# Row groups for the input products, a ring of five experts with a written out first round, and a new order of VectorE's work in the sample stage

## The diff under test

It has three parts. Sample stage: within the 16 steps n of a sequence, the states of the sequence before come after step 2, turns, fractions and trig at 3, 3 and 5, the scans at 13 and after 15, the first addition of rope sums at 10, the second ahead of the second scan. Input products: the four masked copies are one plain copy, and each product reads its 32 rows of it. Experts: the ring has five slots in turn, the order of loads is 0 to 31, the first round is written out without loops and reads its index columns in place, and SyncE waits for the scatters in place of GpSimd; later rounds are loops of four experts without prefetch. The core of the diff:

```diff
-RING = 4
-STEPS = 4
+RING = 5
+AGAIN = 4
...
-        DVE_AT = {"states": -1, "tail": (1, 2, 5, 7, 9, 14), "fractions": 0, "rope 0": 4, "copy rope 1": 4, "scan inputs": 8,
-                  "scan 0": 10, "scan 1": 11, "scale": 12, "copy rope 0": 12, "rope 1": 13}
-        ACT_AT = {"turns": 0, "trig": 2, "exp": 8, "rope 0": 3, "rope 1": 11, "rsqrt 1": 1, "rsqrt 0": 9}
+        DVE_AT = {"states": 2, "tail": (1, 2, 5, 7, 9, 14), "fractions": 3, "rope 0": 4, "copy rope 1": 4, "add rope 0": 10,
+                  "scan inputs": 11, "scan 0": 13, "scan 1": 15, "scale": 12, "copy rope 0": 12, "rope 1": 13}
+        ACT_AT = {"turns": 3, "trig": 5, "exp": 8, "rope 0": 1, "rope 1": 11, "rsqrt 1": 1, "rsqrt 0": 11}
...
-            if t is not None:
-                ve_states(ve, t)
             for n in range(16):
...
+                if n == DVE_AT["states"] and t is not None:
+                    ve_states(ve, t)
...
-                if n == 7:
+                if n == DVE_AT["add rope 0"]:
                     add_rope(0)
...
-                if n == DVE_AT["scan 1"]:
-                    scan(1)
...
                 if n == 15:
                     add_rope(1)
+                if n == DVE_AT["scan 1"]:
+                    scan(1)
...
-            return [f"bu{2 * (4 * m + j) + a}" for j in range(4) for a in range(2)]
+            return [f"bu{2 * (4 * m + j) + a}" for a in range(2) for j in range(4)]
...
-                    bd = bd4[n % 2][:, n // 2]
+                    rows = slice(32 * (n % 4), 32 * (n % 4) + 32)
...
-                    filled(pe.matmul(b[:, 0:T], bd[:, m * P:(m + 1) * P], uT[:, m * T:(m + 1) * T],
+                    filled(pe.matmul(b[:, 0:T], bd[n // 4][rows, m * P:(m + 1) * P], uT[rows, m * T:(m + 1) * T],
...
-                for j in range(4):
-                    ins = ve.tensor_scalar(bd4[a][:, j], b[:, :], C("quad")[:, j:j + 1], None, ALU.mult)
-                was_read(ins, f"bd{a}")
+                was_read(ve.tensor_copy(bd[a], b[:, :]), f"bd{a}")
...
-            load_expert(sp, 0, NE - 1)
+            load_expert(sp, 0, 4)
...
-            sp.wait_ge(S("pool_steps"), 3 + ROWS)
+            written = sp.snap(written, min_val=16 * NE // ROWS, max_val=ROUNDS * 16 * NE // ROWS)
+            for a in range(ROWS):
+                sp.wait_ge(S(f"scattered{a}"), written)
...
-                pool.tensor_copy(gsi[:, s:s + 1], gall[:, column_of(r, e)]).then_inc(S("gather_index"), 1)
-                pool.wait_ge(S("gather_index"), r * NE + e + 1)
-                last = limit(pool, 2 * T - 1, r * NE + e)
+                index = gall[:, k:k + 1]
+                if not isinstance(r, int):
+                    index = gsi[:, s:s + 1]
+                    pool.tensor_copy(index, gall[:, column_of(r, e)]).then_inc(S("gather_index"), 1)
+                    pool.wait_ge(S("gather_index"), (r - 1) * NE + e + 1)
...
-            round_(0)
-            more_rounds(pool, round_)
-            pool.memset(small[0:1, 150:151], 0.0).then_inc(S("pool_steps"), 1)
...
+            xT(0, 0)
+            for k in range(NE):
+                gate_up(0, k)
+                if k + 1 < NE:
+                    xT(0, k + 1)
+                if k:
+                    down(0, k - 1)
+                h_T(0, k)
+            down(0, NE - 1)
```

More of the change, by code:

```diff
@@ L130, with __init__, loaded, experts @@
 NROW = _at
-RING = 4
-STEPS = 4
+RING = 5
+AGAIN = 4
 ROWS = 4
 class Expert:
-    def __init__(self, k, i=0):
-        self.e = i * STEPS + k
+    def __init__(self, k, r=0, i=0):
+        self.e = i * AGAIN + k
         self.buf = k % 2
[L148 to L168, removed]
-            step(k, i)
[L171 to L175, removed]
+        self.rows, self.turn = k % ROWS, i + k // ROWS
+        if isinstance(r, int):
+            self.slot, self.loads = k % RING, k // RING + 1
+        else:
+            self.slot, self.loads = k, LAPS[k] + (r - 1) * (NE // AGAIN) + i + 1
+    def loaded(self, n):
+        return self.loads * n
+LAPS = [len(range(s, NE, RING)) for s in range(RING)]
+def experts(eng, r, step):
+    if isinstance(r, int):
+        for k in range(NE):
+            step(k, 0)
+        return
+    for k in range(AGAIN):
+        step(k, 0)
+    with eng.Fori(1, NE // AGAIN) as i:
+        for k in range(AGAIN):
+            step(k, i)
 class Chain:
@@ L292, in build_program @@
         qrp = R[:, 17792:18304]
-        bd4 = [r[:, 0:2048].rearrange("p (j c) -> p j c", j=4) for r in (QT, KT)]
+        bd = [r[:, 0:512] for r in (QT, KT)]
         braw = LP[:, 1024:1536].rearrange("p (a i c) -> p a i c", a=2, i=LT)
@@ L854, in load_expert @@
         def load_expert(sp, r, k, i=0):
-            ex = Expert(k, i)
+            ex = Expert(k, r, i)
             e, s = ex.e, ex.slot
             sl = bass.ds(e, 1)
-            done = r * NE + (e - (RING - 1) if RING <= k < NE - 1 else 0)
+            if isinstance(r, int):
+                done = max(0, e - (RING - 1))
+            else:
+                done = r * NE + (0 if isinstance(i, int) else e - (AGAIN - 1))
             need(sp, "gate_up_done", done)
@@ L922, in load_lists, with later @@
                     sp.dma_start(lst[SLOTS * a:SLOTS * (a + 1), :], src).then_inc(S("lists_loaded"), 16)
-            def round_(r):
-                load_lists(r)
-                experts(sp, RING, NE - 1 - RING, lambda k, i: load_expert(sp, r, k, i))
-            sp.wait_ge(S("list_rows_written"), 16 * 6)
-            round_(0)
[L931 to L934, removed]
+            written = sp.alloc_register("rows_written")
+            sp.reg_add(written, 16 * NE // ROWS, 0)
+            sp.wait_ge(S("list_rows_written"), 16 * 6)
+            load_lists(0)
+            for k in range(RING, NE):
+                load_expert(sp, 0, k)
+            def later(r):
+                sp.wait_ge(S("lists_ready"), r)
+                load_lists(r)
+                experts(sp, r, lambda k, i: load_expert(sp, r, k, i))
+                sp.reg_add(written, written, 16 * NE // ROWS)
             more_rounds(sp, later)
-            sp.wait_ge(S("pool_steps"), 3 + ROWS)
+            written = sp.snap(written, min_val=16 * NE // ROWS, max_val=ROUNDS * 16 * NE // ROWS)
+            for a in range(ROWS):
+                sp.wait_ge(S(f"scattered{a}"), written)
             for i in range(TT):
@@ L993, in gather @@
             def gather(r, k, i=0):
-                ex = Expert(k, i)
+                ex = Expert(k, r, i)
                 e, s = ex.e, ex.rows
                 need(pool, "x_T", r * NE + e - (ROWS - 1))
-                pool.tensor_copy(gsi[:, s:s + 1], gall[:, column_of(r, e)]).then_inc(S("gather_index"), 1)
-                pool.wait_ge(S("gather_index"), r * NE + e + 1)
-                last = limit(pool, 2 * T - 1, r * NE + e)
+                index = gall[:, k:k + 1]
[3 more added lines that the diff above has]
+                    pool.wait_ge(S("gather_index"), (r - 1) * NE + e + 1)
                 pool.indirect_dma_start(out=Xg[s], out_offset=None, in_=xs_halves,
-                                        in_offset=bass.IndirectOffsetOnAxis(ap=gsi[:, s:s + 1], axis=0),
-                                        bounds_check=last, oob_is_err=False).then_inc(S(f"tokens{s}"), 16)
+                                        in_offset=bass.IndirectOffsetOnAxis(ap=index, axis=0),
+                                        bounds_check=limit(pool, 2 * T - 1, r * NE + e), oob_is_err=False).then_inc(S(f"tokens{s}"), 16)
             def scatter(r, k, i=0):
-                ex = Expert(k, i)
+                ex = Expert(k, r, i)
                 e, s = ex.e, ex.rows
@@ L1009, in scatter, with later @@
                 need(pool, f"scattered{s}", (r * (NE // ROWS) + ex.turn) * 16)
[L1010 to L1016, removed]
+                index = sall[:, k:k + 1]
+                if not isinstance(r, int):
+                    index = ssi[:, s:s + 1]
+                    pool.tensor_copy(index, sall[:, column_of(r, e)]).then_inc(S("scatter_index"), 1)
+                    pool.wait_ge(S("scatter_index"), (r - 1) * NE + e + 1)
+                pool.indirect_dma_start(out=y2_halves, out_offset=bass.IndirectOffsetOnAxis(ap=index, axis=0),
+                                        in_=Yo[s], in_offset=None, bounds_check=limit(pool, 4 * T - 1, r * NE + e),
+                                        oob_is_err=False).then_inc(S(f"scattered{s}"), 16)
+            pool.wait_ge(S("lists_ready"), 1)
+            for k in range(AHEAD):
+                gather(0, k)
+            for k in range(NE):
+                if k + AHEAD < NE:
+                    gather(0, k + AHEAD)
+                scatter(0, k)
+            def later(r):
                 pool.wait_ge(S("lists_ready"), r + 1)
-                for k in range(AHEAD):
-                    gather(r, k)
                 def step(k, i):
-                    gather(r, k + AHEAD, i)
+                    gather(r, k, i)
                     scatter(r, k, i)
```

(52 more changed lines are left out.)

## The computation

```python
# state space: complex poles, 32 groups x 64 states, 16 channels each
bu_re = jnp.einsum('btgc,gpc->btgp', ug, bb_re)
bu_im = jnp.einsum('btgc,gpc->btgp', ug, bb_im)
_, _, h_re, h_im = lax.associative_scan(complex_affine_combine, (a_re, a_im, bu_re, bu_im), axis=1)
...
# sample attention: keys are rebuilt from cached latents and normed over 64 + 32 values
k_nope = jnp.einsum('btr,rhd->bthd', ckv, w_uk)
k = rms_norm(jnp.concatenate([k_nope, k_rope], axis=-1), qk_norm_k)
s = jnp.einsum('bthd,bkhd->bhtk', q, k)
...
# mixture of experts: 32 experts, the best 2 of a group of 8 for each token
hg = jnp.einsum('td,edf->tef', xs, w_gate)
hu = jnp.einsum('td,edf->tef', xs, w_up)
h = jax.nn.silu(hg) * hu * gate[:, :, None]
return jnp.einsum('tef,efd->td', h, w_down)
```

## Baseline

| what | before |
|---|---|
| median of 3 runs | 841.54 us (835.53 to 842.48) |
| the profiled execution, and its span | 835.33 us, span 833.5 us |
| PE, DVE, ACT, POOL busy in the span | 632.1, 381.0, 278.2, 228.5 us |
| of these in 200 to 300 us (sample stage) | PE 81.68, DVE 79.12, ACT 53.87, POOL 48.64 us |
| share of the 16 DMA engines in 600 to 700 us (experts) | 1.03, at 405 GB/s |

### Its profile

The page is one execution under the profiler, slowest core; times in us unless marked ns, Lnnn a source line. Parts: engine busy times, 40 slices in busy tenths (PEclk is TensorE's granted clock), DMA queues, the critical chain, the costliest instruction groups (busy, mean ns, idle before and its releaser), DMA issues.

```text
span 833.5 us, 9543 instructions
## 1 busy us (share of the span) xinstructions
PE 632.1 (76%) x3312; PEld 392.7 (47%) x3312; DVE 381.0 (46%) x677; ACT 278.2 (33%) x525; POOL 228.5 (27%) x246
## 2 busy tenths in 40 slices
PE   3978578797877979697658998339989787879760
PEld 3646264454644545354436645225545444545420
DVE  3235465787869696887857234401111111111103
ACT  4133627645464655646324112012221111111110
POOL 1300004445535254624200000143332233223110
PEclk9999889988979798989879899559999999999985
DMA  8800001010202020131101754419999999999705
GB/s 306 241 0 11 0 1 63 1 57 8 64 0 64 1 63 25 39 133 69 51 1 40 303 198 167 152 24 361 403 405 407 405 406 404 402 402 398 297 25 190
DMA packets 50892, 137.27 MB, mean 165 GB/s; under 512 B 16154, under 2 KB 17460, under 8 KB 50836
## 3 DMA queue, kind: packets, MB, share of 16 engines
q1 hardware_dynamic: 42468, 121.00, 38.0%
q0 software_dynamic: 8384, 15.77, 5.8%
HBM read 136.89 MB, written 11.54 MB: 178 GB/s over the span
## 4 chain that ended last, share of the span: by engine, by line
PE 33%; DVE 23%; DMA 13%; SPq 12%; ACT 10%; issue 7%; POOL 2%; POOLq 0%; DVEq 0%; ACTq 0%
DMA region_ssm_then_ring<-in_w_up 7%; SPq L865 7%; PE bank L1209 6%; DVE region_qT L648 4%; PE bank L1096 4%; SPq L868 3%; PE bank L443 3%; DVE region_qT L615 3%; PE bank L1229 2%; DMA region_cache_then_prompt<-in_w_up 2%; PE bank L1722 2%; ACT region_loop L501 2%; PE bank L1703 2%; DVE region_kT L584 2%; PE bank L1691 2%
## 5 line engine op out<-in xcount | busy, mean ns | idle before, releaser
L443 PE MATMUL bank<-w_uk,region_loop 128*128 128x512 f32 x256 | 157.9, 702 | 37.6 <-ACT region_loop L501 37.6
L1209 PE MATMUL bank<-region_ssm_then_ring,on_projection_then_w_out 128*64 128x256 f32 x768 | 96.5, 408 | 29.8 <-DMA region_ssm_then_ring<-in_w_up 28.9
L648 DVE TENSOR_REDUCE region_qT<-region_loop 128x8 f32<-128x512 f32 x128 | 86.4, 677 | 55.2 <-ACT region_loop L501 55.1
L501 ACT ACTIVATE region_loop<-bank 128x512 f32<-128x512 f32 x128 | 75.3, 591 | 89.1 <-PE bank L443 68.6
L1209 PEld LDWEIGHTS bank<-region_ssm_then_ring,on_projection_then_w_out 128*64 128x64 f32 x768 | 64.7, 147 | 55.1 <-issue 32.4
L444 PEld LDWEIGHTS bank<-region_w_uq,region_loop 128*128 128x128 f32 x256 | 54.7, 214 | 73.0 <-issue 73.0
L1545 DVE SCALAR_TENSOR_TENSOR on_projection_then_w_out<-on_projection_then_w_out,bank 128x128 f32<-128x128 f32 x32 | 9.2, 288 | 167.3 <-ACT on_projection_then_w_out L1328 167.3
L443 PEld LDWEIGHTS bank<-w_uk,region_loop 128*128 128x128 f32 x256 | 46.3, 213 | 45.6 <-ACT region_loop L501 40.0
L1328 ACT ACTIVATE on_projection_then_w_out<-bank 128x128 f32<-128x128 f32 x32 | 8.9, 277 | 148.5 <-PE bank L1209 148.5
L392 POOL TENSOR_TENSOR region_ssm_then_ring<-region_ssm_then_ring 128x640 f32<-128x640 f32 x8 | 12.3, 1533 | 154.0 <-ACT region_ssm_then_ring L516 154.0
L1229 PE MATMUL bank<-region_ssm_then_ring,on_projection_then_w_out 128*64 128x512 f32 x192 | 46.4, 604 | 0.0
(11 more groups left out here) (363 smaller groups left out, 1188.7 us busy)
## 6 DMA issues: line engine op xcount, KB each, us to landing
region_ssm_then_ring<-in_w_gate SPq DMA_DIRECT2D x24, 1024.0 KB, 13.2
region_ssm_then_ring<-in_w_up SPq DMA_DIRECT2D x24, 1024.0 KB, 19.9
region_ssm_then_ring<-in_w_down SPq DMA_DIRECT2D x24, 1024.0 KB, 19.4
region_cache_then_prompt<-in_w_gate SPq DMA_DIRECT2D x7, 1024.0 KB, 13.0
region_cache_then_prompt<-in_w_up SPq DMA_DIRECT2D x7, 1024.0 KB, 19.4
region_loop<-in_w_down SPq DMA_DIRECT2D x7, 1024.0 KB, 19.6
on_projection_then_w_out<-in_w_out SPq DMA_DIRECT2D x1, 4096.0 KB, 12.7
region_ssm_then_ring<-in_w_in SPq DMA_DIRECT2D x2, 1856.0 KB, 9.5
```

What stands on the lines that cost most here:

```text
L443: pe.matmul(ps[n % 2][:, :], lat, w_uk[:, :], start=True, stop=True).then_inc(S("keys_made"), 1)
L501: act.activation(sq[n % 2], ps[n % 2][:, :], ACT.Square, scale=QK ** -0.5).then_inc(S("squared"), 1)
L648: ve.tensor_reduce(n2[:, c:c + H], v3(sq[n % 2], H), AX, ALU.add).then_inc(S("summed"), 1)
L1209: ins = pe.matmul(o, XgT[s][:, c:c + SLOTS], w[:, d, :, g * P:(g + 1) * P], start=(d == 0), stop=(d == KD - 1))
```

## On the chip

New time over old: 0.9725, so faster.

The kernel after the change took 817.83 us (median of 4 runs, 813.6 to 819.8) against 841.78 us before (median of 4 runs, 835.53 to 842.48): a ratio of 0.9725 with a 95% interval of 0.9663 to 0.9786, or 18 to 28 us less. The profiled execution took 816.68 us with a span of 814.9 us (before: 835.33 and 833.5), so the two traces differ by 18.6 us, somewhat less than the medians.

A forecast was written before the change was run, and what follows sets the result against it. Prediction: VectorE, TensorE and ScalarE in lockstep through two buffers of key squares in the sample stage; weight transfers bound the experts. 10 + 4.5 + 6.5 + 3.5 + 1, about 26 us, takes 841.5 to 815 us, range 801 to 828.

The forecast's parts named there:

- the input products: Before the loop: masked copies in two blocks become two plain copies and products use 32 rows each, 4.5 us saved.
- The sample stage: Sample loop: both rope adds move out of GpSimd's products, net 10 us saved.
- 16 at seven boundaries: Sample loop: seven boundaries between sequences save 2 to 2.5 us each, 16 us.
- 6 at the last sequence: End of sample loop: scan, products and states after the last key sum have little to cover them, 6 us lost.
- 3.8 us removed: Sample stage: VectorE's rope add, 4.01 us beside GpSimd's products, moves out of them, 3.8 us of stall removed.
- 2 us of new stall: Sample stage: VectorE's mask add (L567) now comes about 4 us into products of 6 us, 2 us of stall added.
- The 852 us that the prediction weighed as the other side: Whole kernel: boundaries lose 2 to 3 us each, last sequence adds 6, unrolled code slows experts; slower had chance 0.03.
- its blocked mask add: Sample stage, in the 852 us case: mask add blocked as long as the rope add was; boundaries lose 2 to 3 us.
- The experts: Expert stage: 6.5 us from the earlier scatter, 3.5 us from landing and walk, 1 us from the first gather.
- The walk over the empty rounds: End of expert stage: SyncE does early the landing and walk that held GpSimd before its memset, 3.5 us saved.
- the index copy: Start of expert stage: without this copy the first gather comes 1 us sooner.
- The gate-up that is gone from behind the last awaited one: End of expert stage: last weights to land are last computed, so no second gate-up follows; scatter 6.5 us earlier.

## Review

### Why the prediction was right in its total and wrong in two of its terms

The forecast was 815 us, 26 us faster, and 817.83 us was measured, 18 to 28 us faster. That the total came out is luck: two errors of about 10 us each, one too low and one too high, cancelled.

**The main cause of the measured outcome** is the input products, which the prediction had at 4.5 us. With that part alone the kernel took 822.33 us against 838.48, a ratio of 0.9823, or 15 us (10 to 20). By the medians it is the largest of the three parts, though its interval overlaps that of the experts' part (6 to 16). The prediction looked at the masked copies on VectorE and left the products behind them as slow as they were. What it missed: four products that use 32 rows each, on four different groups of rows of TensorE, come at 0.29 us apiece where a product over all 128 rows came every 0.54 us. With the masked copies all kept and only the products put on row groups, the kernel took 829.39 us, a ratio of 0.9872, and the stretch of the products fell from 22.5 to 14.9 us. The rest, some 5 us by the traces, is the plain copies, about what the prediction had for them. A product on 32 rows is not recorded as shorter: its shortest records last 0.43 us, as those on 128 rows do, but they begin about twice as often and overlap. Products on 32 rows of one and the same group were not run. The row that would have told was in the trace: in that stretch TensorE was busy for 12.93 of 13 us, so the products were the limit, not the copies of their results (0.44 and 0.48 us each, on two engines in turn). The Trainium skill, "TensorE: Matmul & The Clock Gate", section "Part 3: Packing small matmuls — row/col tiling", says that small products on distinct row groups run concurrently, with 3.07 times the rate for four of them measured there on 512 columns. The trace agrees in kind; the factor here, on 320 columns, is 1.9, at a granted clock of 0.82 where the slower products had 1.00.

**The sample stage** was to bring 10 us: 16 at seven boundaries, less 6 at the last sequence. With the new order alone the kernel took 837.18 us, a ratio of 0.9984 (0.9949 to 1.0019), so at most 4 us. The sum was off to begin with: 3.8 us removed less 2 us of new stall is 1.8 at each boundary, or 12.6 at seven, not 16. But the step that failed is the first one, 3.8 us removed at each boundary. VectorE's small rope add did last 4.0 us beside GpSimd's products, though at five of the seven boundaries only. The Trainium skill, "SBUF — State Buffer", section "SBUF: two separate sides", says that a VectorE instruction with two inputs in SBUF and a GpSimd instruction that reads SBUF exclude each other for the whole of it. The trace agrees that the add waits; it waits until the last of three products has ended. But the next thing in VectorE's order was the states, which read those same products. With the add moved behind the states and nothing else changed, it took 0.21 us at the boundary where it had taken 4.01, VectorE was idle for 4.05 us in its place, and the kernel took 838.22 us against 839.27: no change that can be measured. What could give something was the move of the states to step 2, with work ahead of them while GpSimd runs; it was not run by itself. The new order did take some 27 us of waits for ScalarE's squares from TensorE. It also put the states, 1.6 us and their wait for GpSimd's products, in front of VectorE's 2 us maximum, for which TensorE's queue waits: 25.6 us in all, where it was 1.3. With the maximum put ahead of the states the kernel took 828.85 us, about 8 us less than with the new order as it stands, so this wait is what took the gain. The estimate of 2 us new stall on the mask add was wrong in size too: in the trace after, it lasts 0.25 us in the median and 1.51 us once. So it was the wrong suspect. The 6 us at the last sequence do show: TensorE waits 9.8 us for the last states where it waited 4.2. The 852 us that the prediction weighed as the other side did not come either: its blocked mask add was seen once, for 1.51 us, and the experts' stage did not get slower.

**The experts** were to bring 6.5 + 3.5 + 1 = 11 us, and with this part alone the kernel took 828.49 us, a ratio of 0.9868 (0.981 to 0.9925), 6 to 16 us. The walk over the empty rounds ahead of GpSimd's memset was 5.8 us, not the 3.5 forecast, but SyncE's three issues that follow took 3.2 us in place of 1.4, so that about 4 us are left, near the forecast. Why one of these issues takes 2.26 us (1.61 with the experts' part alone, 0.4 before) was not tried. The size that was off is the index copy: ahead of the first gather it was worth 0.3 us, not 1: the gather came 1.07 us after the lists with the copy and 0.80 without it, as GpSimd spends about 0.8 us from the end of a wait to the start of such a transfer, behind the copy (0.81) as behind the lists (0.80). The gate-up that is gone from behind the last awaited one gave 6.4 us as forecast. About 2 us of it were given back, since the last awaited weights landed 239.4 us after the stage began, where it was 237.2 before (238.8 with the experts' part alone). What delays them wasn't tried and stays open.

The ratios of the three parts alone multiply to 0.9678, inside the interval of the whole (0.9663 to 0.9786).

### What to carry to other kernels

An instruction that is stretched by another engine costs only what its engine would have done in that time: look at the next instruction in the same queue, and if that needs the very work it is held up by, the stall is free. Where block diagonal weights are padded with zeros, slice the rows instead: it takes away the masking and, where TensorE is busy without a gap, lets products on different row groups overlap. Here that was worth 7.7 us for the overlap and some 5 us for the masking. When work is put between two others on an in-order engine, ask who waits for what comes behind it. Here the states ahead of the maximum cost about 8 us.

### What the runs showed of the hardware

The same kind of collision came in two lengths. In the kernel before, the rope add waited 4.01 us, past the ends of three GpSimd products in a row, although each of these is an instruction of its own. In the kernel after, the mask add that met GpSimd's second product waited for the end of that one only:

```profile
146.83 1.53 POOL L404 TENSOR_TENSOR region_ssm_then_ring<-region_ssm_then_ring 128x640 f32<-128x640 f32 x1
146.92 1.51 DVE L567 TENSOR_TENSOR region_ssm_then_ring<-region_w_uq,constants 64x64 f32<-64x64 f32 x1
148.32 1.52 POOL L405 TENSOR_TENSOR region_ssm_then_ring<-region_ssm_then_ring 128x640 f32<-128x640 f32 x1
```

Which of the two happens wasn't tried. The last scatter of the expert rows took 4.04 us to land before, 2.37 us after and 5.86 us with the experts' part alone, and between 2.34 and 5.86 us in the eight traces of this study, so the ends of two single traces can differ by 3.5 us for this alone. What sets it wasn't tried.
